# A new order of the weights in HBM for a hybrid attention layer on eight cores

**Trace summary.** How to read it: one execution, slowest core, us unless ns; L and a number is a source line. 1 busy time by engine, 2 the same in 40 slices (tenths; PEclk the granted TensorE clock), 3 DMA queues, 4 the chain that set the end, 5 groups by cost and what they waited for, 6 DMA issues and landing times.

```text
span 383.1 us, 4177 instructions; the slowest of 8 cores (380.9 to 383.1 us)
## 1 busy us (share of the span) xinstructions
PE 316.4 (83%) x1754; PEld 163.4 (43%) x1754; DVE 109.6 (29%) x287; ACT 68.4 (18%) x146; POOL 9.9 (3%) x24
## 2 busy tenths in 40 slices
PE   0578979999769999998797999999676767686874
PEld 0536646676566743422334465643112222243332
DVE  0966983113032688002300120174000010100003
ACT  2933222202032322221121112010020000000002
POOL 1500000000000000002000000000000000000000
PEclk9989999999969999999989999998689988999898
DMA  7999999999999999999999999999999999999981
GB/s 206 281 346 346 341 342 342 336 337 337 339 340 349 340 339 329 328 352 342 346 346 346 339 346 349 334 346 341 332 346 349 340 339 347 344 330 333 347 300 52
DMA packets 12059, 125.68 MB, mean 328 GB/s; under 512 B 1780, under 2 KB 2230, under 8 KB 4104
## 3 DMA queue, kind: packets, MB, share of 16 engines
q1 hardware_dynamic: 11680, 124.98, 95.8%
q10 hardware_dynamic: 360, 0.44, 0.3%
HBM read 124.79 MB, written 0.61 MB: 327 GB/s over the span
## 4 chain that ended last, share of the span: by engine, by line
DMA 48%; PE 42%; DVE 5%; SPq 3%; issue 1%; ACT 1%; DVEq 0%; ACTq 0%
DMA ring<-in_w_rows 48%; PE ps L390 18%; PE ps L410 3%; PE ps L411 3%; PE ps L412 3%; PE ps L696 2%; PE ps L718 2%; PE ps L420 2%; DVE w_lo L963 1%; PE ps L650 1%; PE ps L624 1%; PE ps L644 1%; PE ps L661 1%; SPq L314 1%; DVE rot L1032 1%
## 5 line engine op out<-in xcount | busy, mean ns | idle before, releaser
L390 PE MATMUL ps<-ring,x_own 128*64 128x512 f32 (+1 forms) x576 | 132.6, 601 | 14.6 <-DMA ring<-in_w_rows 14.6
L390 PEld LDWEIGHTS ps<-ring,x_own 128*64 128x64 f32 x576 | 38.8, 141 | 83.4 <-issue 62.2
L410 PE MATMUL ps<-x_hi,w_hi 128*128 128x256 f32 x144 | 43.2, 300 | 16.4 <-DVE x_lo L971 13.8
L411 PE MATMUL ps<-x_lo,w_hi 128*128 128x256 f32 x144 | 42.1, 293 | 0.0
L412 PE MATMUL ps<-x_hi,w_lo 128*128 128x256 f32 x144 | 42.1, 292 | 0.0
L410 PEld LDWEIGHTS ps<-x_hi,w_hi 128*128 128x128 f32 x144 | 29.2, 203 | 21.6 <-issue 20.5
L718 PE MATMUL ps<-ring,m_t 128*64 128x512 f32 (+1 forms) x168 | 28.0, 479 | 11.0 <-DMA ring<-in_w_rows 11.0
L963 DVE TENSOR_TENSOR w_lo<-ring,w_hi 128x512 fp32r<-128x512 f32 x36 | 23.0, 700 | 37.9 <-ACT w_hi L749 37.8
L749 ACT CAST w_hi<-ring 128x512 fp32r<-128x512 f32 x36 | 19.6, 617 | 54.0 <-DMA ring<-in_w_rows 54.0
L411 PEld LDWEIGHTS ps<-x_lo,w_hi 128*128 128x128 f32 x144 | 29.0, 201 | 0.0
L412 PEld LDWEIGHTS ps<-x_hi,w_lo 128*128 128x128 f32 x144 | 28.9, 201 | 0.0
(11 more groups left out here) (291 smaller groups left out, 265.6 us busy)
## 6 DMA issues: line engine op xcount, KB each, us to landing
ring<-in_w_rows SPq DMA_DIRECT2D x52, 2048.0 KB, 24.6
ring<-in_w_rows SPq DMA_DIRECT2D x10, 1024.0 KB, 25.2
x_all<-in_x_all SPq DMA_DIRECT2D x4, 512.0 KB, 11.3
ring<-in_w_rows SPq DMA_DIRECT2D x8, 256.0 KB, 15.0
x_raw<-in_x_own SPq DMA_DIRECT2D x1, 384.0 KB, 12.6
out_new_kv<-own_kv ACTq DMA_DIRECT2D x1, 216.0 KB, 12.0
out_y<-hg ACTq DMA_DIRECT2D x1, 192.0 KB, 2.6
out_y<-hg SPq DMA_DIRECT2D x1, 192.0 KB, 3.2
```

The costliest lines, as they stand in the source:

```text
L390: last = nc.tensor.matmul(ps[64 * half:64 * half + 64, n % 2, 0:cols.stop - cols.start], x_own[:, k, :], w[:, i, cols], start=k == 0, stop ...
L410: nc.tensor.matmul(out, w_hi[:, k, :], x_hi[:, k, :], start=k == 0, stop=False)
L411: nc.tensor.matmul(out, w_hi[:, k, :], x_lo[:, k, :], start=False, stop=False)
```

**Starting point.**

- time of two runs: 386.33 and 387.57 us, median 386.95 us
- the profiled execution: its own time, and its span: 384.91 us, 383.1 us (core 6; the others 380.9 to 382.6)
- busy share of the span: PE, DVE, ACT, POOL: 83%, 29%, 18%, 3%
- bytes moved by the 16 DMA engines of core 6: 125.68 MB, mean 328 GB/s
- the chain of work that ended last: DMA 48%, PE 42%, DVE 5%, SyncE's queue 3%
- instructions in which the engines waited for loads of the ring: ACT 54.0 us in 7 waits, PE at lines 390, 696 and 718 39.5 us in 25

**Reference program.**

```python
D_MODEL, SEQ, DEC_SEQ, PAST_LEN = 2048, 256, 32, 256      # PROJ_WIDTH = 9872

def layer(h, qpos, past, norm_g, w_in, w_uq, q_norm_g, kv_norm_g, w_uk, w_uv, w_o_a, w_o_b, w_out):
    xn = rmsnorm(h, norm_g)
    aq, ak, av, agate, iq, ik, iw, cq, ckv, kr, bgate, mg = split_proj(xn @ w_in)     # 2048 x 9872
    ...
    o_a = dsa_attend(...)                                   # top-k sparse attention, 8 heads
    y_a = (o_a * jax.nn.silu(agate)) @ w_o_a                # 1024 x 2048
    cq = rmsnorm(cq, q_norm_g)
    qb = jnp.einsum('btc,chd->bthd', cq, w_uq)
    ...
    o_b = mla_attend(...)                                   # uses w_uk, w_uv
    y_b = (o_b * jax.nn.silu(bgate)) @ w_o_b                # 1024 x 2048
    g = jax.nn.sigmoid(mg)
    m = g[..., :D_MODEL] * y_a + g[..., D_MODEL:] * y_b
    h = h + m @ w_out                                       # 2048 x 2048
```

**Modification.** The same loads, of the same sizes, go in the same order to the same places of SBUF. Only the place of the bytes in HBM is another: `w_rows` now has 16 rows, and in each row, for each load, the pieces of eight neighbouring partitions stand side by side (8 times 16 KB, 128 KB in one run, for a load of two chunks). The source of each DMA is a view with three dimensions, 16 groups by 8 partitions by the columns of the load; its target is unchanged. The host makes the new order before the kernel runs.

```diff
 LOADS = loads()
+GROUP = 8
 LANDING = landing_counts()
...
                 first, width = STARTS[ORDER[i]], n * WIDTHS[ORDER[i][0]]
                 sp.dma_start(ring_cols[:, SLOT * (i % RING):SLOT * (i % RING) + width],
-                             d["w_rows"][:, first:first + width]).then_inc(landed[i % RING], 16)
+                             d["w_rows"][:, GROUP * first:GROUP * (first + width)].rearrange("g (j n) -> g j n", j=GROUP))\
+                    .then_inc(landed[i % RING], 16)
...
     for name, c in ORDER:
         rows[:, STARTS[name, c]:STARTS[name, c] + WIDTHS[name]] = chunks[name][c]
+    ends = [STARTS[ORDER[i]] for i, _ in LOADS[1:]] + [ROW_END]
+    rows = np.concatenate([rows[:, STARTS[ORDER[i]]:end].reshape(P // GROUP, -1) for (i, _), end in zip(LOADS, ends)], axis=1)
     return rows, rows_in(cols(COL_IW, IDX_HEADS), KD).reshape(P, KD, IDX_HEADS)
```

**Predicted.** The prediction took the stream of weight loads, mostly near 342 GB/s, to bound the kernel. Its one term, 0.4% more rate, took 1.4 us off 386.95 us: 385.5 us, range 378 to 389 us.

**Outcome.** New time over old: 1.494, so slower.

The changed kernel takes 577.68 us (median of 11 runs, 573.45 to 579.5) against 386.22 us for the kernel before (10 runs, 385.49 to 387.57): a ratio of 1.494, 95% interval 1.490 to 1.4975. The forecast was 385.5 us, with a range of 378 to 389 us. Ratios leave out the runs in which one half of the chip was over 1% longer than the other at a lower granted clock, two of the 11 here and all three with the engines shifted by eight pieces among them, so this one isn't quite that of the two medians.

The account below looks back on a forecast made before the run.

Parts of the forecast that it names:

- the stream of weights bounds the kernel: Weight loads on core 6: rate mostly near 342 GB/s, their queue busy for 95.8% of the span.
- the end moves with its rate and with little else: Last part of the chain: almost only loads, 26.79, 25.11 and 13.43 us, with 5.38 us of TensorE between two.
- the ring's loads: Weight loads of 121.6 MB: 52 of 2 MB, 10 of 1 MB, 8 of 256 KB; 356 us at 342 GB/s.
- the change removes no byte, load or wait: Weight loads: a 16 KB piece stays one run into one partition, so as many packets as before were expected.
- only the address of the next piece is nearer: Source of the weight loads: claimed as the only difference, able to give just a better HBM rate.
- The sum: Whole kernel: 386.95 us less 1.4 us for 0.4% more load rate, giving 385.5 us.
- the nearness of the pieces in HBM would give a little: HBM reads of weights: a slightly better rate, little because pieces are already long; 0.4%, 1.4 us.
- The strongest way to the other side: Weight loads slower, at 328 GB/s: 371 us of loads, kernel about 402 us; slower by over 2% given chance 0.07.
- a meeting in HBM: Weight reads: sixteen groups, 7.4 MB apart and in step, meet in the same parts of HBM; within the 0.07 chance.
- the price of the three-dimensional source in packets: Weight loads: the three-dimensional source costs packets; the other way to about 402 us, within the 0.07 chance.

**Why the prediction was wrong.**

The main cause of the measured outcome: with the sixteen groups outermost in the description of each load, the loads run at 218 GB/s instead of 342. It is the description and not the new place of the bytes: with the bytes in the old order and only the description changed, the kernel took 570.21 us, and with neighbouring pieces side by side but 128 rows outermost it took 393.52 us, beside 392.17 us for the kernel before. And the loss depends on which of the 16 DMA engines are in step: in one run in which small extra loads put each engine e four pieces (of 16 KB, one partition each) away from its partner e + 4, and also from e + 8, the changed kernel took 460.88 us; with e and e + 4 left in step, and only e and e + 8 shifted by as much, it took 581.83 us. The reading that fits all of this is that engines e and e + 4 write partitions 32 apart and get in each other's way; that part is inferred.

Point by point:

- That the stream of weights bounds the kernel, and that the end moves with its rate and with little else: right, and the reason why the loss is so large. The 121.6 MB of the ring's loads take 356 us at 342 GB/s and 558 us at 218 GB/s, 202 us more, and the kernel lost 191 us.
- That the change removes no byte, load or wait, and the packets stay as many: right, 12,059 both times.
- That "only the address of the next piece is nearer": this is the step that failed. The diff also turned the source from 128 rows into 16 groups of 8, and with that, as far as the runs tell, went the old sharing of the work among the DMA engines. I had read the view as a way of naming the same pieces, and the description of the change says likewise that only the place of the bytes in HBM is another. The sum rested on this and had one term, 0.4% more rate, 1.4 us off; the rate of the loads fell by 36%, from 342 to 218 GB/s.
- That the nearness of the pieces in HBM would give a little: no such gain showed. With each load one run of 2 MB, the ratio was 1.0019 (0.9994 to 1.0043).
- The strongest way to the other side, given 7%, named both a meeting in HBM and the price of the three-dimensional source in packets, at about 402 us. Neither is what happened: the packets stayed 12,059, and with the sixteen groups 4 KB further apart the loss was still there (570.21 us). It was sized by 328 GB/s, the lowest rate that the kernel before shows between its start and its end, so that 218 could not come out. (The groups are 7,424 KB apart, 7.6 MB and not 7.4.) The rival that was missing was another sharing of the pieces among the engines.

The Trainium skill bears on this in DMA: Bandwidth & Descriptors. Its section The descriptor swizzle states that a transfer of 128 partitions is dealt out so that every engine writes one port of SBUF of its own: engine 0 gets partitions 0 to 3 and 32 to 35, not 0 to 7. The same page's section Why a DMA increments its semaphore by 16 and not by 1 says, under How many engines (k), that the number is the largest up to 16 that divides the slowest dimension of both sides; for 16 and 128 that is still sixteen. By the table in SBUF — State Buffer, section Door 1: The DMA port swizzle, partitions 0 to 3 share a port with 32 to 35, and 4 to 7 with 36 to 39. So if each engine takes eight consecutive partitions in order, engines 0 and 4 are on the same port at every piece, as are 1 and 5, and only 8 of the 16 ports work at a time. The first page's section Where 436 GB/s comes from gives 435.2 GB/s for all sixteen ports, half of which is 217.6. The runs agree, with 218 GB/s in the flat stretches, and so does the pairing that the two runs with shifted engines point to. By that figure and 125.68 MB the span would be an estimated 577.6 us; it was 576.9 us.

What stays open: the kept trace doesn't show which engine wrote which partition. That each engine had eight consecutive partitions is inferred, from the halved rate and from which shift helped (the extra loads of 4 and 12 groups were taken to run on the lowest 4 and 12 engines). That the meeting is at the SBUF end and not at the HBM end is inferred as well: the pairing fits the table of ports, and with the groups moved in HBM by a padding the rate was still near 220 GB/s, but no run wrote to other partitions with the same reads. And how much of the gain to 460.88 us any unevenness among the engines would give is not known: with eight pieces instead of four, which by the pairing should give nothing, the kernel took 583.04 us, but the median core 531.8 us against 568.4 us in the changed kernel.

**What to carry to other kernels.**

Keep the 128 partitions as one outermost dimension on both sides of a DMA that has to run at full rate: here 128 x 2 pieces of 8 KB cost 0.8%, in one run, and 16 x 8 pieces of 16 KB cost half as much time again. When a layout changes, look at what the new view does to the description of the transfer before asking what the new addresses do to the memory; and judge a DMA stream by its GB/s, since its engines were as busy at 218 GB/s as at 342. If long runs in HBM are wanted, lay out each load as one block with the rows of its 128 partitions behind one another; but where the pieces are 16 KB already, nothing was to be had from it.

**What was not expected of the hardware.**

- Cores leave the low rate by themselves: 318 to 331 GB/s for six slices in one core of the changed kernel, after two thirds of the span at 224 to 271, and then back.
- Most cores stay at it almost to the end: seven of eight in the profiled execution of the changed kernel needed 539.9 us or more, as did 90 of the 96 cores of all its executions. If it is engines in step that make the low rate, they seldom drift apart by themselves.
- One core can do better than the 342 GB/s of the kernel before: 392 to 395 GB/s over three slices (355 to 390 us) in core 4 with the engines shifted by eight pieces, while core 5 ran at 270 to 304 GB/s and core 1 at 223 to 228. So the 342 GB/s of the kernel before are less than one core's DMA engines can carry. The Trainium skill, HBM Reference, section Specifications (TRN2), gives about 358 GB/s for each of the two cores of a pair that share a memory; the 342 of the kernel before lies just under it. That the 395 came out of what another core left unused is not shown.
- Issuing one load took SyncE's queue 536 ns with 16 groups outermost, against 327 ns with 128 rows and 367 ns with 128 x 2. That is hardly on the path here (SyncE's queue is 2% of the chain), but it is a mark in the trace that the two descriptions are handled in different ways.
